# A token-mixer and FFN layer on eight cores: scan steps placed behind the projection, masking moved to VectorE, third attention group reordered

## The edit

Eight things are moved or exchanged; the arithmetic of the layer stays.

1. **Mask.** For the second sequence and for blocks 16 to 47 of the first (`fused`), the mask matmul goes. VectorE does one `tensor_tensor_reduce` per head in its place: scores plus mask, times -0.125, written back to PSUM, with the minimum over the row and the earlier group's value as the result. The exponential then uses scale -1. Blocks 0 to 15 of the first sequence keep the old way.
2. **Third group's order.** Residues are sorted by r mod 4, then r.
3. **Scan steps.** Every scan input and output stands in the half step behind the projection; of the first sequence from block 30, of the second from 26 as before. VectorE's products come half a step after the inputs, its scan and GpSimd's products another half step later.
4. **ScalarE** does the Gelu behind `evac`, as the half step with the output is now the odd one.
5. **Projection and turn of U** in the first sequence: two pieces per block in blocks 12 to 19 (one per block in 12 to 27 before), turns one per block in 20 to 27.
6. **Scan loads.** `sp_c_gs` loads only `matg`; the tables have a call of their own, `sp_c_tab`, one SP step later.
7. **Setup of the first sequence.** The write of the last octet's matrices and its sixteen Toeplitz transfers come one SP step earlier; the first scan loads move from SP steps 28, 29, 30, 32 to 27, 28, 29, 30.
8. **Gate weights** of the second sequence: GpSimd's steps 36 and 40 in place of 31 and 33.

```diff
-    for _r in range(_dil):
+    for _r in sorted(range(_dil), key=lambda r: (r % 4, r) if _dil == 16 else r):
...
-        OUT_AT = {s_ + 4: o_ for o_, s_ in enumerate(SETUP)}
-        TOEP_AT = {s_ + 5: o_ for o_, s_ in enumerate(SETUP)}
+        OUT_AT = {s_ + 4 - (o_ == 7): o_ for o_, s_ in enumerate(SETUP)}
+        TOEP_AT = {s_ + 5 - (o_ == 7): o_ for o_, s_ in enumerate(SETUP)}
         TAB_AT = {12: (0, 0), 13: (0, 1), 14: (0, 2), 20: (1, 0), 22: (1, 1), 24: (1, 2)}
         TFUNC_AT = {15: 0, 25: 1}
-        TOUT_AT = {14: 0, 24: 1}
+        TOUT_AT = {14: 0, 23: 1}
...
+        def fused(q, ix):
+            return q == 1 or ix >= 16
...
-        U_AT = [{2 * (12 + i): i for i in range(16)}, {2 * (6 + i): i for i in range(16)}]
-        UT_AT = [{58 + o: o for o in range(8)}, {44 + o: o for o in range(8)}]
+        U_AT = [{24 + i: i for i in range(16)}, {2 * (6 + i): i for i in range(16)}]
+        UT_AT = [{2 * (20 + o): o for o in range(8)}, {44 + o: o for o in range(8)}]
         TG, TY, TT = [{}, {}], [{}, {}], [{}, {}]
-        for q_, first in enumerate((33, 26)):
-            TG[q_][0], TG[q_][1] = 2 * first, 2 * first + 1
+        for q_, first in enumerate((30, 26)):
+            for o_ in range(8):
+                TG[q_][o_] = 2 * (first + (0, 1, 3, 5, 7, 9, 11, 13)[o_]) + 1
+                TY[q_][o_] = 2 * (first + (2, 4, 6, 8, 10, 12, 14, 15)[o_]) + 1
             for ch_ in range(4):
-                it_ = first + 1 + 4 * ch_
-                TY[q_][2 * ch_] = 2 * it_
-                TY[q_][2 * ch_ + 1] = 2 * it_ + (4 if ch_ < 3 else 2)
-                TT[q_][ch_] = 2 * it_ + (6 if ch_ < 3 else 4)
-                if ch_ < 3:
-                    TG[q_][2 * ch_ + 2] = 2 * it_ + 2
-                    TG[q_][2 * ch_ + 3] = 2 * it_ + 7
+                TT[q_][ch_] = TY[q_][2 * ch_ + 1] + 1
...
+        TB_AT = [{o: sp_index(TG[q_][o - 2] // 2 + 2) for o in range(2, 8)} for q_ in range(NSEQ)]
...
         def dve_c(e, q, t):
-            if t - 1 in GS_AT[q]:
-                o = GS_AT[q][t - 1]
+            if t - 2 in GS_AT[q]:
+                o = GS_AT[q][t - 2]
...
-            if t in GS_AT[q]:
-                o = GS_AT[q][t]
+            if t - 1 in GS_AT[q]:
+                o = GS_AT[q][t - 1]
...
         def pool_c(e, q, t):
-            if t - 1 in GS_AT[q]:
-                o = GS_AT[q][t - 1]
+            if t - 2 in GS_AT[q]:
+                o = GS_AT[q][t - 2]
...
             e.dma_start(out=matg[o % 2][:], in_=ssm_mats[o][:, 0:MAT_M3]).then_inc(sg[f"matg{o % 2}_in"], 16)
+
+        def sp_c_tab(e, q, o):
+            n = q * 8 + o
             if o >= 2:
                 e.wait_ge(sg["c_p"], 2 * (n - 1))
...
+                if TB_AT[q][o] == ix:
+                    sp_c_tab(e, q, o)
...
-        C_FIRST = [{29: (sp_c_gs, 1), 30: (sp_c_y, 0), 32: (sp_c_y, 1)}, {7: (sp_c_gs, 1), 8: (sp_c_y, 0), 10: (sp_c_y, 1)}]
+            sp_c_tab(e, q, 0)
+
+        C_FIRST = [{28: (sp_c_gs, 1), 29: (sp_c_y, 0), 30: (sp_c_y, 1)}, {7: (sp_c_gs, 1), 8: (sp_c_y, 0), 10: (sp_c_y, 1)}]
...
                         e.wait_ge(sg["b_exp"], 2 * (n - 1) + 1 + par)
-
-                    e.matmul(bS2[par][:, :].rearrange("p (j k) -> p j k", j=2)[:, :, lo:256], lhsT=identb[:],
-                             rhs=smask[:].rearrange("p (j k) -> p j k", j=2)[:, :, lo:256], start=True, stop=False)
+                    if not fused(q, ix):
+                        e.matmul(bS2[par][:, :].rearrange("p (j k) -> p j k", j=2)[:, :, lo:256], lhsT=identb[:],
+                                 rhs=smask[:].rearrange("p (j k) -> p j k", j=2)[:, :, lo:256], start=True, stop=False)
                     pb = par * 64
                     for jj in range(2):
                         lhs = kcur[pb:pb + 64, jj * 128:(jj + 1) * 128]
                         ks = slice((2 + jj) * 128, (3 + jj) * 128)
                         if BLOCKS[ix][3] > 0:
-                            e.matmul(bS2[par][:, jj * 256:jj * 256 + 128], lhsT=lhs, rhs=kprev[pb:pb + 64, ks], start=False, stop=False)
-                        ins = e.matmul(bS2[par][:, jj * 256 + 128:jj * 256 + 256], lhsT=lhs, rhs=kcur[pb:pb + 64, ks], start=False, stop=jj == 1)
+                            e.matmul(bS2[par][:, jj * 256:jj * 256 + 128], lhsT=lhs, rhs=kprev[pb:pb + 64, ks], start=fused(q, ix), stop=fused(q, ix))
+                        ins = e.matmul(bS2[par][:, jj * 256 + 128:jj * 256 + 256], lhsT=lhs, rhs=kcur[pb:pb + 64, ks], start=fused(q, ix), stop=fused(q, ix) or jj == 1)
...
-                                           func=AF.Exp, scale=0.125, bias=ob[ix % 4][:, 260 + h:261 + h])
+                                           func=AF.Exp, scale=-1.0 if fused(q, ix) else 0.125, bias=ob[ix % 4][:, 260 + h:261 + h])
...
+                if q == 1 and ix == 0:
+                    e.wait_ge(sg["smask_in"], 32)
                 for par in range(2):
+                    if fused(q, ix):
+                        e.wait_ge(sg["b_score"], 2 * n + par + 1)
+                        for h in (par, par + 2):
+                            seen = bS2[par][:, (h // 2) * 256 + lo:(h // 2) * 256 + 256]
+                            first = 3.0e38 if ix < G1 else st[ix % 4][:, 260 + h:261 + h]
+                            ins = e.tensor_tensor_reduce(out=seen, in0=seen, in1=smask[:, lo:256], scale=-0.125, scalar=first,
+                                                         op0=ALU.add, op1=ALU.min, accum_out=ob[ix % 4][:, 260 + h:261 + h])
+                        ins.then_inc(sg["b_negmax"], 1)
+                        continue
...
-                if q == 0 and ix == 31:
+                if q == 0 and ix == 28:
...
-                if ix == 36 - 5 * q:
+                if ix == 36:
                     load_dp(e, 0)
-                if ix == 40 - 7 * q:
+                if ix == 40:
...
-                if ix == (28, 6)[q]:
+                if ix == (27, 6)[q]:
...
+                    if load == sp_c_gs:
+                        sp_c_tab(e, q, o)
```

More of the change, by code:

```diff
@@ L596, in u_bank, with t_bank @@
             return bC[1] if q == 0 else bC[i % 2]
+        def t_bank(q, o):
+            return bC[1] if q == 0 else bC[o % 2]
         def pe_c(e, q, t):
@@ L615, in pe_c @@
                     e.wait_ge(sg["c_u"], q * 16 + 16)
-                    if q == 0:
-                        e.wait_ge(sg["s_kact"], 8)
-                        e.wait_ge(sg["s_kdve"], 8)
-                if o >= 2:
+                if q == 0 and o >= 1:
+                    e.wait_ge(sg["c_ucopy"], q * 8 + o)
+                if q == 1 and o >= 2:
                     e.wait_ge(sg["c_ucopy"], q * 8 + o - 1)
@@ L623, in pe_c @@
                         o_ = (gl * 2 + k) * 128
-                        ins = e.transpose(bfv(bC[o % 2])[:, o_:o_ + 128], YF[:, o * 4 + gl, k, :], identb[:])
+                        ins = e.transpose(bfv(t_bank(q, o))[:, o_:o_ + 128], YF[:, o * 4 + gl, k, :], identb[:])
                 ins.then_inc(sg["c_utr"], 1)
@@ L631, in pe_c @@
                     e.wait_ge(sg["c_ucopy"], q * 8 + 8)
+                    if q == 0:
+                        e.wait_ge(sg["s_kact"], 8)
+                        e.wait_ge(sg["s_kdve"], 8)
                 elif o == 1:
@@ L716, in dve_c @@
                 e.wait_ge(sg["c_utr"], q * 8 + o + 1)
-                e.tensor_copy(out=U[:, o * 1024:(o + 1) * 1024], in_=bfv(bC[o % 2])[:, :]).then_inc(sg["c_ucopy"], 1)
-            if t in GS_AT[q]:
-                o = GS_AT[q][t]
+                e.tensor_copy(out=U[:, o * 1024:(o + 1) * 1024], in_=bfv(t_bank(q, o))[:, :]).then_inc(sg["c_ucopy"], 1)
+            if t - 1 in GS_AT[q]:
+                o = GS_AT[q][t - 1]
                 n = q * 8 + o
@@ L1038, in maxima @@
                                     axis=mybir.AxisListType.X, op=ALU.max).then_inc(sg["b_max"], 1)
-                    e.wait_ge(sg["b_max"], 2 * n + par + 1)
+                    e.wait_ge(sg["b_max"], 2 * ix + par + 1)
                     if ix < G1:
@@ L1705, in _ @@
                 dve_all(e)
+    mybir.codegen_inst_isa_subclasses(nc)
     return nc
```

## The program it belongs to

```python
ATTN_GROUPS = ((128, 1), (512, 4), (2048, 16))   # window, dilation
...
q = partial_rope(qkv[:, :, 0], pos)
k = partial_rope(qkv[:, :, 1], pos)
for gi, (window, dilation) in enumerate(ATTN_GROUPS):
    o_g, lse_g = dilated_group_attention(q[:, :, sl], k[:, :, sl], v[:, :, sl], window, dilation)
alpha = jax.nn.softmax(jnp.stack(lses, axis=0), axis=0)
attn = jnp.sum(alpha[..., None] * outs, axis=0)
attn_d = attn @ w_attn_out
ssm_out = s5_branch(u, ...)        # 32 groups of 16 channels, 64 complex states each; gelu, then a GLU
merged = gate[:, :, 0] * attn_d + gate[:, :, 1] * ssm_out
x = x + merged @ w_out
h2 = rmsnorm(x, norm_ffn_g)
x = x + (silu(h2 @ w_ffn_gate) * (h2 @ w_ffn_up)) @ w_ffn_down
```

## Where the time went without the edit

| | us |
|---|---|
| median of three runs | 2223.49 (2218.11 to 2455.42) |
| time of the profiled execution | 2215.33 |
| its span on the slowest core (the eight: 2198.3 to 2213.8) | 2213.8 |
| TensorE busy | 2013.8 (91%) |
| weight loads | 1069.1 (48%) |
| VectorE busy | 968.2 (44%) |
| ScalarE busy | 906.7 (41%) |
| GpSimd busy | 348.1 (16%) |

### One profiled run, no edit

The page is one execution under the profiler, slowest core; times in us unless marked ns, Lnnn a source line. Parts: engine busy times, 40 slices in busy tenths (PEclk is TensorE's granted clock), DMA queues, the critical chain, the costliest instruction groups (busy, mean ns, idle before and its releaser), DMA issues.

```text
span 2213.8 us, 37292 instructions; the slowest of 8 cores (2198.3 to 2213.8 us)
## 1 busy us (share of the span) xinstructions
PE 2013.8 (91%) x11817; PEld 1069.1 (48%) x12040; DVE 968.2 (44%) x1666; ACT 906.7 (41%) x1751; POOL 348.1 (16%) x644
## 2 busy tenths in 40 slices
PE   4788877799999998577999998999999999999998
PEld 2555566444445666454444444444444444444443
DVE  5986566445555447454445422232222323232312
ACT  4656647524544555474225213232423232332311
POOL 1666544200002234341000020000000000000000
PEclk9999989799999999887999999999999999999999
DMA  6635557572234333627322595212020202020201
GB/s 177 140 87 141 140 156 189 113 179 79 79 115 112 103 74 111 159 74 145 113 95 79 109 203 117 74 39 76 21 95 20 95 20 95 20 95 10 86 1 58
DMA packets 81133, 215.52 MB, mean 97 GB/s; under 512 B 15408, under 2 KB 37168, under 8 KB 76720
## 3 DMA queue, kind: packets, MB, share of 16 engines
q1 hardware_dynamic: 73600, 166.45, 23.3%
q0 software_dynamic: 7344, 46.66, 12.6%
HBM read 205.48 MB, written 57.39 MB: 119 GB/s over the span
## 4 chain that ended last, share of the span: by engine, by line
PE 74%; DMA 6%; issue 6%; ACT 6%; DVE 4%; POOL 2%; SPq 2%; DVEq 0%; another core or an unknown queue 0%; ACTq 0%; POOLq 0%
PE bank L1642 14%; PE bank L1621 14%; PE bank L1626 14%; PE bank L1325 5%; PE bank L1330 5%; PE bank L799 4%; PE bank L1374 3%; PE bank L1346 2%; PE bank L1351 2%; DMA st<-att 2%; PE bank L805 2%; PE bank L610 2%; PE bank L1341 1%; PE bank L848 1%; DMA xst<-x 1%
## 5 line engine op out<-in xcount | busy, mean ns | idle before, releaser
L1621 PE MATMUL bank<-h2fm,wgu 128*128 128x512 bf16 x1382 | 329.9, 379 | 2.5 <-DVE xres L1430 1.2
L1626 PE MATMUL bank<-h2fm,wgu 128*128 128x512 bf16 x1378 | 329.9, 379 | 1.6
L1599 DVE TENSOR_TENSOR actb<-silu,bank 128x512 bf16<-128x512 f32 x176 | 121.1, 688 | 426.4 <-PE bank L1626 412.9
L1642 PE MATMUL bank<-wd,actb 128*128 128x512 bf16 x1376 | 305.2, 380 | 1.7
L1561 ACT ACTIVATE silu<-bank 128x512 f32<-128x512 f32 x176 | 105.1, 597 | 406.9 <-PE bank L1621 405.5
L1621 PEld LDWEIGHTS bank<-h2fm,wgu 128*128 128x128 bf16 x1408 | 137.7, 98 | 167.5 <-issue 1.6
L1626 PEld LDWEIGHTS bank<-h2fm,wgu 128*128 128x128 bf16 x1408 | 137.8, 98 | 166.1
L1642 PEld LDWEIGHTS bank<-wd,actb 128*128 128x128 bf16 x1408 | 136.9, 98 | 160.2 <-issue 1.4
L949 ACT ACTIVATE prob<-bank,ob 128x256 bf16<-128x256 f32 (+1 forms) x384 | 140.0, 428 | 135.5 <-DVE ob L1043 88.7
L799 PE MATMUL bank<-wg,h_fm 128*128 128x512 bf16 x711 | 180.2, 397 | 7.6 <-DMA wg<-wqkv 2.0
L1037 DVE TENSOR_REDUCE mx<-bank 128x2 f32<-128x256 f32 (+1 forms) x192 | 109.2, 569 | 89.8 <-PE bank L837 59.6
(11 more groups left out here) (192 smaller groups left out, 2895.5 us busy)
## 6 DMA issues: line engine op xcount, KB each, us to landing
xst<-x SPq DMA_DIRECT2D x32, 512.0 KB, 7.0
xres<-x SPq DMA_DIRECT2D x32, 512.0 KB, 5.0
x1buf<-xres SPq DMA_DIRECT2D x32, 512.0 KB, 3.3
xf<-x1buf SPq DMA_DIRECT2D x32, 512.0 KB, 4.4
xr<-x1buf SPq DMA_DIRECT2D x32, 512.0 KB, 3.4
out<-xr SPq DMA_DIRECT2D x32, 512.0 KB, 2.6
maty<-ssm_mats SPq DMA_DIRECT2D x16, 896.0 KB, 7.0
dpw<-wdp POOLq DMA_DIRECT2D x8, 1664.0 KB, 16.8
```

The lines of the kernel that those rows point to most:

```text
L1599: e.tensor_tensor(out=AC3[:, c, :], in0=silu[m % 2][:], in1=banks[2 + m % 2][:, :], op=ALU.mult).then_inc(sg["f_act"], 1)
L1621: ins = e.matmul(banks[m % 2][:, :], lhsT=W[:, kc, cs], rhs=H2[:, kc, :], start=kc == 0, stop=kc == 7)
L1626: ins = e.matmul(banks[2 + m % 2][:, :], lhsT=W[:, 8 + kc, cs], rhs=H2[:, kc, :], start=kc == 0, stop=kc == 7)
L1642: ins = e.matmul(bF[k % 3][:, :], lhsT=AC3[:, c, i * 128:(i + 1) * 128], rhs=WDF[c][:, half * 512:(half + 1) * 512], start=c == 0, stop=c ...
```

## Measured

Run time went down by 2.5%.

The changed kernel takes 2166.8 us (median of four runs) against 2220.8 for the kernel before; the ratio is 0.975, with an interval of 0.9715 to 0.9791. The profiled execution took 2161.5 us; its span is 2160.0, against 2213.8 before. Each of the two medians holds one run in which a die was disturbed (2236.2 and 2455.4 us); the ratio leaves these out. The forecast of 2164 stands close to the measured time, but not by its own sum: the second sequence gave more than was forecast and the first almost nothing. That the two misses cancel in part is luck.

A forecast was written before the change was run, and what follows sets the result against it. No one engine bounds it all: TensorE the second sequence's first 26 blocks, a load stall two, mutual waits the scan blocks. Terms -15 -20 -13 -15 = -63, 3 given back: 2223.5 - 60 = 2164 us; range 2130 to 2200.

The forecast's parts named there:

- Mask on TensorE, -15 us: Second sequence's first 26 blocks: without mask matmuls TensorE saves 0.6 us in 22 blocks and 0.4 in 4, -15 us.
- VectorE pays 0.6 us a block more: Blocks with the new mask: four operations with reads take 2.4 us against 1.9, or 1.9 against 1.3.
- The slower case: Rival: the new VectorE operation costs much more than its width says and bounds all 80 blocks; some 2300 us, chance 0.05.
- the 3 us that were given back: First sequence, blocks 16 to 29: allowance for VectorE's extra 0.6 us where table work fills it; -63 becomes -60.
- The stall, -20 us: Second sequence's two long blocks: third group's order and later gate loads take them from 34.6 to 14.6 us.
- The second sequence's other scan blocks, -13 us: Eight blocks from 57.9 to 53 us (-5, mask) and the last eleven from 76.2 (-8).
- First sequence, -15 us: Attention with scan of the first sequence, scan starting at block 30 in place of 33: 412.5 us against 427.5.
- So the first input comes near 290: First sequence: last Toeplitz set one SP step earlier moves the first scan input from 296.4 to near 290 us.
- The doubled U pieces, counted at nothing: First sequence, blocks 12 to 19: early blocks pay what later ones get back, 0 us; if not given back, 15.
- the 7.3 us that were taken: Cost of a scan block after the change, taken between 6.0 to 6.1 us (busiest engine) and 8.25 (no gain).
- One of the prediction's own signs of being wrong: The prediction is wrong if a wait for st or scan matrices of over 10 us stands in the chain.
- the rival that the start at block 30 buys nothing: First sequence gains 0 since TensorE waits for matrices at 292 us or later; 2182 us, chance 0.10.

The follow-up runs named there:

- e3: Changed kernel with the mask put back on TensorE in all blocks, with the earlier reductions and small operations; 2194.7 us, ratio 0.992 to the kernel before.
- e7: Kernel before with the mask on VectorE and nothing else changed; 2204.0 us, ratio 0.993 to the kernel before.
- e8: Changed kernel with one U piece per block in 12 to 27 again and first sequence's scan from block 32; 2160.9 us, ratio 0.975 to the kernel before.

## Afterwards

### Why the prediction was right, and where it was not

- *Mask on TensorE, -15 us.* Right: 159.9 became 145.0 on the profiled cores, and e3 and e7 tie it to the mask.
- *VectorE pays 0.6 us a block more.* Wrong in sign: it pays 1.50 instead of 1.91. The step that failed was to add the durations of operations and reads as if they followed one another; the rows show them overlapping. The slower case falls with it. So does the reason for the 3 us that were given back for VectorE's extra work in the first sequence: there is no extra work. Blocks 19 to 27 did take 3 us longer in e7 and e8, for a cause that stays open, though not in the changed kernel against e3. The Trainium skill (VectorE: DVE Perf Modes, "Rules for kernel authors") advises to keep the number of operations low; here their number doubled and the time fell. It also calls the reduction the slowest operation there and one to restructure. That restructuring paid, the rows bear out; that it is the slowest they do not, as the scan's product of 128 x 512 operands (L730) takes 0.68 us like the reduction over as many (0.69).
- *The stall, -20 us.* The size was right, 34.6 to 12.5 on the profiled cores and 30.2 to 12.5 on the mean of all. Of its two reasons only the gate loads are shown; the order of group three brought nothing beside them.
- *The second sequence's other scan blocks, -13 us.* Under-sized: 57.9 to 47.4 and 76.2 to 65.9 make -21. The term counted only the mask in the eight blocks and took the steps for nothing there. The new steps were worth 4.7 there without the mask, and more with it.
- *First sequence, -15 us.* Wrong: 427.5 to 425.8. The failing sentence is "So the first input comes near 290"; it came at 307.2 on the profiled core. Moving SP's steps forward was taken to move the transfers, without asking when ScalarE has the table that SP now waits for earlier, nor how full SP's queue is. The doubled U pieces, counted at nothing, cost 10 us by block 18, but nearly 9 come back by block 30, as the prediction had said. The scan blocks themselves did better than the 7.3 us that were taken: blocks 34 to 47 took 6.4 each. The wait ate it. On the mean of the cores block 30 came 5.1 us later than before, and the rest of the stage was only 7.6 shorter. One of the prediction's own signs of being wrong came true here: a wait of over 10 us for the scan's matrices.

So the rival that the start at block 30 buys nothing held for the first sequence, and on the profiled cores the second sequence gave 8 us more than its terms. The profiled span fell by 53.8 us, not 60: 56.6 in the second sequence's attention, 1.7 in the first's, less about 4.5 in the other stages. Part of the 56.6 lies in the cores compared, as the profiled one before had one of the two longest stalls; on the mean of the eight cores the second sequence's attention gave 49.9, against 48 in the terms, and the first's 2.4.

A version with the Toeplitz transfers spread (v2, 2154.9 us) ends the first sequence's attention 9.9 us before the changed kernel does, on the mean of the cores. The intervals of the totals still overlap.

### What to carry to other kernels

Before a transfer is moved earlier in a queue, find out when the engine that makes its data gets there: a queue that waits holds up everything behind it, other consumers' loads included. A large weight load that no one needs soon belongs behind the small loads that someone waits for, or these have to be issued well ahead; in v2 the load beside it was no shorter, only earlier than needed. And when a step moves from one engine to another, look at what the steps left there cost in waits on each other, not only at durations.

### What the runs showed of the hardware

Four fused operations on VectorE, each followed by the read of its accumulator, start 0.35 to 0.39 us apart although one lasts 0.43 to 0.47. Loads that are short elsewhere (`st`, 128 x 264, median 3.1 us in the changed kernel; `tab`, 128 x 512, median 5.8) took 16.9 to 27 us in the chains shown, when queued beside a gate load of 1.7 MB. Sixteen Toeplitz transfers of 16 or 32 KB hold SP for 9.9 to 11.7 us, 0.62 to 0.73 us each. A small VectorE operation on two SBUF operands (128 x 2) took 0.16 us alone and up to 0.80 beside a GpSimd operation (e3, from 820 to 960 us); the fused operation, with one operand in PSUM, took 0.30 to 0.49 in all its 320 uses on the profiled core.
